# Storing each weight tile as two blocks of half rows in an 8-core encoder-layer kernel

## The chip, the cores and the metric

One Trainium2 chip, 8 cores, each running the same program on its own 32 of the 256 tokens. The metric is the device time of the slowest core, in microseconds (us). The cores exchange nothing: every core loads all dense weights from its own copy in HBM, and gathers its own expert rows.

## The reference

```python
h = rmsnorm(x); p = h @ W_in                    # 2048 -> 2048 (gMLP) + 832 (latents)
A = gmlp_mixer(z_a)                             # gelu, rmsnorm, masked mixing over positions
B = mla_mixer(c_q, c_kv, k_rope)                # latent attention: w_uq, w_ukv, 8 heads
x = x + concat(A, B) @ W_out                    # 2048 x 2048
xb = rmsnorm(x)                                 # PEER: product-key experts
q = xb @ w_q                                    # 2048 x 2048
# per token and head: top 16 of 128 x 128 key pairs, gate = softmax of their scores
x = x + sum_k gate_k * gelu(u[expert_k] . xb) * v[expert_k]   # 8 heads x 16 experts of 16384
```

All arrays are float32. Each dense weight is used once per core; each expert row (2048 numbers, 8192 bytes) is fetched because a token picked it.

## The kernel before, in words

The kernel streams everything through one SBUF buffer, `ring`, of 14 slots of 128 partitions x 2048 float32 (1 MiB each, 8192 bytes in a partition). The uses of the ring are numbered in one order: 8 tiles of `w_lat` (rows of 6656 bytes), 4 of `w_uq` (6144), 2 of `w_ukv` (8192), 16 of `w_z`, 16 of `w_out`, 16 of `w_pq` (8192 each), and then 63 whole expert gathers (32 of `peer_u`, 31 of `peer_v`) and one last `peer_v` gather cut into two sides of 4096-byte rows.

The SyncE queue (SP in the profile) issues all weight transfers in that order with `load` (L258 to L262). `load` waits until the matmuls of the tile that used the slot 14 uses earlier are done (semaphore `w_used`), and issues one transfer of 128 rows, one for each partition. Between them SP issues the small inputs, four pieces of `xt`, and `subkeys`. GpSimd (POOL) issues the gathers (L345), each of 128 rows of 8192 bytes picked by an index column; the first needs the indices of the first half of the heads (`idx_ready`).

TensorE works through the tiles in the same order (`quarters`, L682, for most; L704, L757, L770, L819 for the rest). The query projection takes 16 `w_pq` tiles: 8 for the first four heads, 8 for the last four. TensorE's queue holds, by hand: tiles 0 to 8, `turn_retrieval(0)`, tile 9, `key_scores(0)`, tiles 10 to 13, `spread_picks(0)` (L899), tiles 14 and 15. VectorE picks the top keys and pairs between `key_scores(0)` and `spread_picks(0)` (L589 to L637), then turns them to indices (L641, L642). The gather stage follows: for each of 32 tiles of picks VectorE makes dot products with the `u` rows (L660), ScalarE the gelu (L440), TensorE the weighted sum of the `v` rows (L943; L952 for the last one's sides), VectorE the last addition (L669).

```python
def load(n, src, width=D):
    if n >= SLOTS:
        sp.wait_ge(*freed(n - SLOTS))
    sp.dma_start(ring[:, n % SLOTS, 0:width], src).then_inc(slot_in[n % SLOTS], 16)
```

Of the kernel before, what the change touches and what calls it, by code (L numbers as in the profile page):

```python
# [26 lines left out]
P = 128  # L27
SEQ = 256
D = 2048
KD = D // P  # L30
# [4 lines left out]
HEADS = 8  # L35
NOPE, ROPE, QK = 128, 64, 192
HR = ROPE // 2
Q_RANK, KV_RANK = 512, 256
LAT = Q_RANK + KV_RANK + ROPE
KVC = KV_RANK + ROPE  # L40
GW = 1024
# [3 lines left out]
HALVES = 2  # L45
# [4 lines left out]
SIDES = 2  # L50
# [7 lines left out]
SLOTS = 14  # L58
N_LAT, N_UQ, N_UKV, N_Z, N_OUT, N_Q = KD // 2, Q_RANK // P, KV_RANK // P, KD, KD, KD
# [36 lines left out]
def build(nc, d, out):  # L96
    ctx = ExitStack()

    def sb(name, shape, dt=F32):
        return ctx.enter_context(nc.sbuf_tensor(name, shape, dt))  # L100

    def sem(name):
        return ctx.enter_context(nc.semaphore(name))

    with ctx:
        ring = sb("ring", [P, SLOTS, D])
# [111 lines left out]
        slot_in = [sem(f"slot_in{s}") for s in range(SLOTS)]  # L218
# [9 lines left out]
        def freed(n):  # L228

            if n < G0:  # L230
                return S["w_used"], n + 1
            what, tile = GATHERS[n - G0]
            return (S["dots"] if what == "u" else S["v_used"]), tile + 1
# [22 lines left out]
        @block.sync  # L256
        def _(sp):
            def load(n, src, width=D):  # L258
                if n >= SLOTS:

                    sp.wait_ge(*freed(n - SLOTS))
                sp.dma_start(ring[:, n % SLOTS, 0:width], src).then_inc(slot_in[n % SLOTS], 16)  # L262

            for n in range(N_LAT):
                if n < 4:
                    sp.dma_start(xt[:, 4 * n:4 * n + 4, :], d["xt"][:, 4 * n:4 * n + 4, :]).then_inc(xt_in[n], 16)
                if n == 0:
                    sp.dma_start(gains[:, :], d["gains"]).then_inc(S["gains_in"], 16)
                    sp.dma_start(quarter_rows[0:QUADS, :], d["quarter_rows"]).then_inc(S["quarter_rows_in"], 16)
                load(LAT0 + n, d["w_lat"][n], 2 * LAT)  # L270
                if n == 4:
                    sp.dma_start(consts[:, :], d["consts"]).then_inc(S["consts_in"], 16)
            for n in range(N_UQ):
                load(UQ0 + n, d["w_uq"][n], HEADS * QK)
            for n in range(N_UKV):
                load(UKV0 + n, d["w_ukv"][n])
            for n in range(N_Z):
                load(Z0 + n, d["w_z"][n])
            sp.dma_start(ws[:, :, :], d["ws"]).then_inc(S["ws_in"], 16)
            sp.dma_start(x_quad[:, :], d["x_quad"]).then_inc(S["x_quad_in"], 16)  # L280
            for n in range(N_OUT):
                load(OUT0 + n, d["w_out"][OUT_ORDER[n]])

            sp.wait_ge(S["w_used"], OUT0)
            sp.dma_start(subkeys, d["subkeys"]).then_inc(S["sub_in"], 16)
            for n in range(N_Q):
                load(Q0 + n, d["w_pq"][n])

            for side in range(SIDES):
                sp.wait_ge(S["y_ready"], side + 1)  # L290
                sp.dma_start(out[side], xn[:, side * SC:(side + 1) * SC]).then_inc(S["y_sent"], 16)
            sp.wait_ge(S["y_sent"], SIDES * 16)
# [742 lines left out]
```

## Time and profile before

| what | value |
|---|---|
| median of 3 runs | 419.86 us (419.69 to 419.97) |
| span of the profiled execution (slowest core, core 3) | 418.6 us |
| spans of the 8 cores in it | 414.9 to 418.6 us |
| moved by DMA | 133.82 MB, mean 320 GB/s |
| TensorE busy | 66% |
| VectorE busy | 36% |
| GpSimd busy | 17% |
| ScalarE busy | 9% |

The profiled execution is one run of its own; the span runs from the first to the last instruction of its slowest core, and the median of the timed runs is 1.3 us above it. In the profile one transfer appears as packets: one packet of a row's size for each row, and small packets of a few bytes that report a transfer's end (one for each of the 16 DMA engines).

### The profile page before, as it was taken

Reading aid. Unit: us, or ns where it says so; the run is one execution under the profiler, and the core shown is the slowest. Engines: PE = TensorE matmul, PEld = TensorE weight load, DVE = VectorE, ACT = ScalarE, POOL = GpSimd, SP = SyncE. Lnnn points to the kernel's source line nnn. Section 1 sums busy time; section 2 is a strip of 40 time slices with the busy share of each in tenths; the row PEclk is TensorE's granted clock in tenths of the full one; section 3 lists DMA queues with packets and bytes.
Section 4 is the critical chain, followed back from the end, with each engine's and each line's share of the span. In section 5 each row is a group of like instructions: output and inputs, shape, how many; then the busy total and the mean of one; then the engine's idle time right before and its main releaser. Section 6 shows DMA issues by size and latency. Waiting matters only on the chain. (4 is left out here: it accounts for less than half of the span.)

```text
span 418.6 us, 3606 instructions; the slowest of 8 cores (414.9 to 418.6 us)
## 1 busy us (share of the span) xinstructions
PE 277.5 (66%) x1439; PEld 88.8 (21%) x1439; DVE 151.8 (36%) x253; ACT 38.9 (9%) x91; POOL 70.5 (17%) x86
## 2 busy tenths in 40 slices
PE   3869699999985556457733864664664665564663
PEld 1435364463321002112211110110110110010110
DVE  2270333510032002802646574344334344424343
ACT  3220223121020001001011000000000000000000
POOL 1000200000030000000174343332322322330000
PEclk9989789997999555855555595566566555655575
DMA  7999999999999999999389999999999999999994
GB/s 192 307 329 332 337 346 338 328 335 336 335 333 341 338 336 326 334 333 341 145 242 323 337 341 333 333 346 330 337 332 327 342 339 340 333 333 321 346 332 178
DMA packets 19897, 133.82 MB, mean 320 GB/s; under 512 B 2340, under 2 KB 2852, under 8 KB 5288
## 3 DMA queue, kind: packets, MB, share of 16 engines
q1 hardware_dynamic: 10520, 66.47, 47.8%
q0 software_dynamic: 9360, 67.11, 47.6%
q8 instruction: 11, 0.18, 0.2%
q14 instruction: 6, 0.05, 0.0%
HBM read 133.32 MB, written 0.26 MB: 319 GB/s over the span
## 5 line engine op out<-in xcount | busy, mean ns | idle before, releaser
L660 DVE CUSTOM_DVE_ANT_0 sq<-ring,psum 128x2048 f32<-128x2048 f32 x32 | 73.2, 2287 | 91.4 <-PE psum L927 86.4
L943 PE MATMUL psum<-ring,coef 128*32 128x512 f32 x248 | 55.6, 983 | 70.3 <-DMA ring<-in_peer_v,idx 67.1
L927 PE MATMUL psum<-xt,ht 96*128 96x512 bf16 x128 | 56.7, 595 | 7.3 <-DVE dot L660 7.3
L345 POOL DMA_INDIRECT ring<-in_peer_u,idx x32 | 30.5, 953 | 156.3 <-DVE idx L642 83.1
L682 PE MATMUL psum<-ring,xt 128*32 128x256 f32 x256 | 28.0, 584 | 14.9 <-DMA ring<-in_w_pq 14.9
L345 POOL DMA_INDIRECT ring<-in_peer_v,idx x31 | 29.0, 936 | 30.8 <-PE psum L943 20.8
L819 PE MATMUL psum<-ring,ht 128*128 128x512 f32 x64 | 33.8, 652 | 0.0
L682 PE MATMUL psum<-ring,mixt 128*32 128x512 f32 x128 | 22.3, 799 | 11.8 <-DMA ring<-in_w_out 11.7
L927 PEld LDWEIGHTS psum<-xt,ht 96*128 96x128 bf16 x128 | 13.6, 128 | 70.9 <-issue 52.4
L943 PEld LDWEIGHTS psum<-ring,coef 128*32 128x32 f32 x248 | 6.7, 132 | 95.2 <-issue 80.7
L704 PE MATMUL psum<-ring,ht 128*128 128x320 f32 x64 | 24.0, 502 | 0.0
L440 ACT ACTIVATE dot_act<-dot 128x1 f32<-128x1 f32 x32 | 6.5, 203 | 183.0 <-DVE dot L660 183.0
L682 PE MATMUL psum<-ring,ht 128*32 128x128 f32 (+1 forms) x256 | 18.1, 356 | 6.8 <-DMA ring<-in_w_lat 6.8
L456 DVE CUSTOM_DVE_ANT_0 sq<-sq 128x1024 f32<-128x1024 f32 x1 | 3.5, 3490 | 36.4 <-ACT sq L411 36.4
L682 PEld LDWEIGHTS psum<-ring,xt 128*32 128x32 f32 x256 | 9.1, 150 | 32.7 <-DMA ring<-in_w_pq 24.3
L819 PEld LDWEIGHTS psum<-ring,ht 128*128 128x128 f32 x64 | 11.6, 202 | 14.2 <-issue 14.2
L653 DVE TENSOR_SCALAR coef<-patterns,dot_act,gates 128x32 f32<-128x32 f32 x32 | 9.6, 300 | 11.0 <-DVE dot L660 10.3
L704 PEld LDWEIGHTS psum<-ring,ht 128*128 128x128 f32 x64 | 11.9, 207 | 6.7 <-issue 4.6
L568 DVE TENSOR_TENSOR x<-psum,x_quad 128x512 f32<-128x512 f32 x1 | 0.7, 692 | 29.4 <-PE psum L682 29.4
L682 PEld LDWEIGHTS psum<-ring,ht 128*32 128x32 f32 x256 | 5.2, 112 | 28.8 <-issue 19.0
L476 DVE TENSOR_TENSOR ht<-xt,gains 128x1024 f32<-128x1024 f32 x4 | 4.9, 1226 | 15.3 <-DMA xt<-in_xt 15.0
L589 DVE MAX8 sv<-sq 128x8 f32<-128x128 f32 x4 | 1.0, 286 | 25.9 <-ACT sq L433 25.9
(193 smaller groups left out, 191.0 us busy)
## 6 DMA issues: line engine op xcount, KB each, us to landing
ring<-in_w_z SPq DMA_DIRECT2D x16, 1024.0 KB, 30.7
ring<-in_w_out SPq DMA_DIRECT2D x16, 1024.0 KB, 27.9
ring<-in_w_pq SPq DMA_DIRECT2D x16, 1024.0 KB, 34.7
ring<-in_w_lat SPq DMA_DIRECT2D x8, 832.0 KB, 19.9
ring<-in_w_uq SPq DMA_DIRECT2D x4, 768.0 KB, 27.8
xt<-in_xt SPq DMA_DIRECT2D x4, 512.0 KB, 13.0
ring<-in_w_ukv SPq DMA_DIRECT2D x2, 1024.0 KB, 27.0
ht<-in_subkeys SPq DMA_DIRECT2D x1, 1024.0 KB, 33.8
```

The source lines that it names most:

```text
L345: G.indirect_dma_start(ring[:, (G0 + g) % SLOTS, :], None, d["peer_" + what], bass.IndirectOffsetOnAxis(idx[:, half, pair:pair + 1], 0)).t ...
L440: A(dot_act[:, n:n + 1], dot[:, n:n + 1], ACT.Gelu_apprx_tanh).then_inc(S["acts"], 1)
L456: return V.tensor_tensor_reduce(junk_, x, x, 1.0, 0.0, ALU.mult, ALU.add, st[:, cols])
L476: V.tensor_tensor(ht[:, ks, :], xt[:, ks, :], over(gain("mix")[:, ks], SEQ), ALU.mult).then_inc(S["ht_done"], 1)
L589: ins = V.max(sv[:, a, 0:8], sc[:, a, :])
L653: V.tensor_scalar(coef[:, n % 2, :], patterns[:, a:a + T], dot_act[:, n:n + 1], gates[:, half, pair:pair + 1], ALU.mult, ALU.mult).then_in ...
L660: V.tensor_tensor_reduce(junk, ring[:, use % SLOTS, :], psum[:, 4:8, :].rearrange("p b n -> p (b n)"), 1.0, 0.0, ALU.mult, ALU.add, dot[:, ...
L682: ins = MM(psum[T * j:T * (j + 1), b, 0:width], stationary, moving[:, j * width:(j + 1) * width], start=first, stop=last)
L704: ins = MM(bank[1 + b][:, 0:KVC], ht[:, k, b * P:(b + 1) * P], w[:, a * LAT + Q_RANK:(a + 1) * LAT], start=k == 0, stop=k == KD - 1)
L819: MM(bank[4 + m], ht[:, k, 0:P], w[:, GW + m * QC:GW + (m + 1) * QC], start=k == 0, stop=k == KD - 1)
L927: ins = MM(bank[4 + j], pick_row[0:PARTS * T, n % PAIRS].rearrange("p a n -> p (a n)"), x_rows[0:PARTS * T, QC * j:QC * (j + 1)], start=Tr ...
L943: ins = MM(psum[T * j:T * (j + 1), 2, :], coef[:, n % 2, :], w[:, :, j, :], start=n == 0, stop=n == TILES - 2)
```

## The change

Every dense weight tile, stored before as 128 rows of the full width, is stored as two blocks: 128 rows of the left half widths, then 128 rows of the right halves. `load` writes both halves of a partition to the same place as before, so each partition's bytes in the ring are the same as before, made of two rows instead of one. A transfer of a tile has 256 rows of 4096 bytes (3328 for `w_lat`, 3072 for `w_uq`) where it had 128. The gathers, `xt`, `subkeys` and the small inputs are unchanged, and so are all instructions of the other engines.

```diff
@@ load, on the SyncE queue
-                sp.dma_start(ring[:, n % SLOTS, 0:width], src).then_inc(slot_in[n % SLOTS], 16)
+                to = ring[:, n % SLOTS, 0:width].rearrange("p (a n) -> p a n", a=SIDES)
+                sp.dma_start(to, src.rearrange("a p n -> p a n")).then_inc(slot_in[n % SLOTS], 16)
@@ how the weights are stored
+    def halved(w):
+        return np.ascontiguousarray(w.reshape(w.shape[0], P, SIDES, -1).transpose(0, 2, 1, 3))
+
     shared = {
-        "w_lat": two(w_in[0][:, 2 * GW:], LAT),
-        "w_z": np.ascontiguousarray(w_in[0][:, :2 * GW]).reshape(KD, P, 2 * GW),
-        "w_uq": mla_w_uq[0].reshape(N_UQ, P, HEADS * QK),
-        "w_ukv": mla_w_ukv[0].reshape(N_UKV, P, D),
-        "w_out": w_out[0].reshape(KD, P, D),
-        "w_pq": np.concatenate([two(np.ascontiguousarray(w_pq[:, h]), GW) for h in range(HALVES)]),
+        "w_lat": halved(two(w_in[0][:, 2 * GW:], LAT)),
+        "w_z": halved(np.ascontiguousarray(w_in[0][:, :2 * GW]).reshape(KD, P, 2 * GW)),
+        "w_uq": halved(mla_w_uq[0].reshape(N_UQ, P, HEADS * QK)),
+        "w_ukv": halved(mla_w_ukv[0].reshape(N_UKV, P, D)),
+        "w_out": halved(w_out[0].reshape(KD, P, D)),
+        "w_pq": halved(np.concatenate([two(np.ascontiguousarray(w_pq[:, h]), GW) for h in range(HALVES)])),
```

## Rows read from the trace of the kernel before

**Rows 1.** All cores: span and mean granted clock of the slowest.

```profile
core 3: 418.6 us, clock 0.692
```

**Rows 2.** The page: rate in 40 slices, the DMA queues, the chain.

```profile
GB/s 192 307 329 332 337 346 338 328 335 336 335 333 341 338 336 326 334 333 341 145 242 323 337 341 333 333 346 330 337 332 327 342 339 340 333 333 321 346 332 178
...
q1 hardware_dynamic: 10520, 66.47, 47.8%
q0 software_dynamic: 9360, 67.11, 47.6%
...
DMA ring<-in_peer_v,idx 20%; PE psum L943 1%; PE psum L952 0%; DVE xn L669 0%; POOL ring L345 0%; POOLq L338 0%
```

**Rows 3.** Stretches of core 3: each engine's busy time, clock, DMA share, GB/s.

```profile
46.00:96.00 50.00, 46.88 (x269) 25.05 (x269) 17.09 (x39) 13.61 (x28) 2.88 (x8) 0.90 1.00 335
147.00:196.00 49.00, 29.43 (x228) 9.23 (x232) 12.43 (x11) 2.84 (x8) 0.00 (x0) 0.57 1.00 334
220.00:400.00 180.00, 103.56 (x352) 19.75 (x356) 82.45 (x107) 7.67 (x33) 51.83 (x55) 0.59 0.99 335
```

**Rows 4.** The stretch 28:44 on cores 3, 4 (highest rate), 5 (lowest).

```profile
28.00:44.00 16.00, 16.00 (x110) 7.99 (x109) 3.33 (x1) 0.00 (x0) 0.00 (x0) 0.91 1.00 337
...
28.00:44.00 16.00, 15.22 (x114) 8.28 (x112) 2.17 (x3) 0.48 (x2) 0.00 (x0) 1.00 1.00 342
...
28.00:44.00 16.00, 14.91 (x105) 7.82 (x103) 2.40 (x4) 0.90 (x3) 0.00 (x0) 0.96 1.00 330
```

**Rows 5.** DMA view, 46:96 then 28:44: packets; queue's packets, MB, share of 16 engines.

```profile
DMA packets 2298, 16.75 MB, mean 335 GB/s; under 512 B 256, under 2 KB 256, under 8 KB 258
...
q1 hardware_dynamic: 2294, 16.69, 99.3%
...
DMA packets 936, 5.39 MB, mean 337 GB/s; under 512 B 102, under 2 KB 110, under 8 KB 857
...
q1 hardware_dynamic: 935, 5.37, 99.7%
```

**Rows 6.** DMA view, 204.8:206.8 and 410:411.4: the ends of both stages.

```profile
DMA packets 20, 0.13 MB, mean 66 GB/s; under 512 B 4, under 2 KB 4, under 8 KB 4
...
q1 hardware_dynamic: 20, 0.13, 15.6%
...
DMA packets 149, 0.57 MB, mean 404 GB/s; under 512 B 19, under 2 KB 19, under 8 KB 141
...
q0 software_dynamic: 149, 0.57, 98.4%
```

**Rows 7.** DMA view, 14:27 and 407:412: stretches with rows of 4096 bytes.

```profile
DMA packets 894, 4.23 MB, mean 325 GB/s; under 512 B 100, under 2 KB 217, under 8 KB 894
...
DMA packets 354, 1.75 MB, mean 349 GB/s; under 512 B 39, under 2 KB 39, under 8 KB 243
```

**Rows 8.** DMA view, 200:210, core 3.

```profile
DMA packets 164, 1.12 MB, mean 112 GB/s; under 512 B 28, under 2 KB 28, under 8 KB 28
```

**Rows 9.** Timeline of core 3, 192 to 208: start, duration, engine, line, operation.

```profile
192.57 1.94 PE L682 MATMUL psum<-ring,xt 128*32 128x256 f32 x16 [0.50 <-DMA ring<-in_w_pq]
...
204.36 1.93 PE L682 MATMUL psum<-ring,xt 128*32 128x256 f32 x16 [0.53 <-DMA ring<-in_w_pq]
...
205.32 0.29 DVE L637 TENSOR_TENSOR picks<-gate,patterns 128x128 f32<-128x128 f32 x1
...
206.23 1.04 PE L899 MATMUL psum<-patterns,picks 128*128 128x16 f32 x4
...
207.89 1.15 POOL L345 DMA_INDIRECT ring<-in_peer_u,idx  x1 [83.05 <-DVE idx L642]
```

**Rows 10.** SP's issues by tile (ns min/median/max), and its waits.

```profile
L262 SPq DMA_DIRECT2D ring<-in_w_out x16: 327/328/4090, 79.8 to 122.8; - x16
L262 SPq DMA_DIRECT2D ring<-in_w_pq x16: 1277/2641/7740, 128.2 to 175.7; - x16
...
SPq L262 <- PE psum L682: 67.8, 35, 4.7
```

## The prediction

> **What bounds the kernel now.** I read the cores first: the profiled execution ended on core 3 after 418.6 us [rows 1], 1.3 us below the median of 419.86 us. I make every sum on core 3 and add the difference to the 419.86. Then the page's slices [rows 2]: the rate stands at 326 to 346 GB/s from the third slice on, except at about 199 to 220 us. Two stages of nearly equal bytes stand on either side of that hole: 66.47 MB from the SP queue (the weights) and 67.11 MB from the GpSimd queue (the gathers), each with 48% of the time of the 16 DMA engines. The chain that ended last is a gather, then a few short steps. Then stretches of both stages [rows 3]: 335, 334 and 335 GB/s with a DMA share of 0.99 to 1.00, while TensorE is busy 29.43 of 49 us in the later weight tiles. So both stages are paced by DMA, and what links them is the chain of the hole.
>
> That chain [rows 9]: the matmuls of w_pq tile 9 start at 192.57, on the tile's landing; the key scores and VectorE's picking of keys follow and end at 205.32 + 0.29 = 205.61. L899 follows at 206.23, having also waited for tile 13's matmuls (204.36 + 1.93 = 206.29, an end that is modelled). The indices are then made, and the first gather is issued at 207.89. Tile 9's landing plus 15.3 us is thus the first gather, and tile 13 would hold it from the other side. Both are landings of weight tiles, so the change can move the end through the landings alone. The 418.6 - 207.9 = 210.7 us behind the first gather have no changed transfer in them, and I leave them as they are.
>
> **The question in numbers.** The tiles are 8 + 4 + 2 + 48 = 62, of 128 rows each: 7936 rows become 15872. They hold 8 x 832 + 4 x 768 + 50 x 1024 = 60,928 KiB, 62.4 MB, which take 62.4 / 335 = 186 us at the rate of now. Each of the 16 engines gets 7936 / 16 = 496 rows more. One per cent of the rate is 1.9 us; 0.2% of the kernel's time, about what a measurement of it tells from no change, is 0.84 us and so 0.45% of the weight rate.
>
> **What a row costs when nothing disturbs it.** Two ends of stages show it [rows 6]. From 204.8 to 206.8 only a straggler or two still move weights: 20 packets, 4 of them small, in 15.6% of 32 engine-us = 4.99 us. A small packet is worth some 9 ns (my estimate: the two windows give nearly the same answer for any value between 0 and 20), so 16 rows of 8192 bytes take 4.95 us, 0.310 us each. From 410 to 411.4 the last gather's sides move: 149 packets in 98.4% of 22.4 = 22.04 us; 19 are small, 149 - 141 = 8 have 8192 bytes and the other 122 have 4096. (22.04 - 8 x 0.310 - 0.17) / 122 = 0.159 us each. Two half rows take 0.318 where one row takes 0.310: 8 ns for each added row, 2.6%. Fully exposed that is 496 x 8 ns = 4.0 us. As full-time rates these are 16 x 8192 / 0.310 = 423 GB/s and 16 x 4096 / 0.159 = 412 GB/s.
>
> **What a row costs in company.** In 46:96 the queue moves 2294 - 256 = 2038 rows in 99.3% of 800 = 794 us [rows 5]: 0.389 us for a row, 0.079 more than alone. The engines' own pace is therefore not the limit at 335 GB/s; each spends a fifth of its busy time waiting for something all share. Sequential weight tiles and gathers of rows picked at random run at the same 335 [rows 3], as if a common cap held. At a cap the added 8 ns comes out of the 79 ns of waiting and costs nothing. That is the cover; where the waiting belongs to each row or each byte instead, the cover is gone and the price is the 4.0 us.
>
> One stretch weighs the two. 28:44 moves mostly rows of 6144 and 6656 bytes [rows 5]: 935 - 102 = 833 rows of 5.37 MB, 155 rows for each MB against 2038 / 16.69 = 122 in 46:96. Exposed, 33 rows more at 8 ns would add 0.27 us to the engine time of a MB. Seen: 99.7% of 256 / 5.37 = 47.5 against 794 / 16.69 = 47.6 us per MB. The overhead is absorbed there, though the cores scatter from 330 to 342 GB/s in that stretch [rows 4], so a third or half of it could hide in the scatter. I take a tenth of 4.0 us, +0.4 us, near the end that this row speaks for, and keep 0 and +4.0 as the bounds.
>
> The Trainium skill ("DMA: Bandwidth & Descriptors", Why small descriptors are slow) speaks against the change: a fixed 3 cycles for each packet beside one cycle for each 32 bytes. An estimate by it is 2 x 131 cycles against 259, 1.2% of an undisturbed row pair, or 496 x 3.6 ns = 1.8 us where nothing hides it; the row's 8 ns would give 4.0 us.
>
> **SP's issues.** An issue of 128 rows takes 327 ns at least [rows 10]; the longer ones are held up by a full queue. With 256 rows I bound it by 327 and twice that, 654 ns. A tile moves in 1.05 MB / 335 = 3.1 us, so even the upper value is covered five times over. Only ahead of a filled queue is there no cover: at the very start a tile of w_lat in front of the second xt piece may cost 0 to 0.3 us; behind the third piece of data the queue hides it. I take 0. Waiting behind these instructions on SP are only further transfers. SP waits 67.8 us in 35 waits for slots [rows 10], yet the share stays at 1.00, so data is queued deep enough.
>
> The last w_pq issue starts at 175.7 [rows 10] and the last tile lands near 209, so some 7 to 9 tiles are queued. If the queue holds a number of rows rather than of bytes, it will hold half: 4 tiles, 12 us of work. The engines do not run dry by that, and slots free in the same order as now. Cost 0.
>
> **Sum.** 419.86 + 0.4 for the rows + 0 for SP's issues and the queue = 420.3 us.
>
> **Rivals.**
> - Exposed rows: the per-row time adds up instead of vanishing in the waits. For it: the 79 ns of waiting are uneven, and an engine on its own pace gains nothing from the cap. Against it: 28:44. Price +0.8 to +4.0 us, at most 423.9.
> - Rows of 4096 bytes meet the shared limit worse, for instance because one engine jumps between two blocks 512 KiB apart. For it: 14:27, with a part of xt's 4096-byte rows in it, ran at 325 GB/s [rows 7], though after a cold start and with rows 16 KiB apart. At 325 for the weights: 62.4 / 325 - 62.4 / 335 = +5.7 us, 425.6; it decides once the rate is under 333.5.
> - The other side, faster: shorter rows share the common limit better, and the cap rises. For it: the last 5 us, with two thirds of the data rows at 4096 bytes, ran at 349 GB/s [rows 7], and the best core reached 342 with rows of 6144 and 6656 [rows 4]. Against it: in 407:412 engines were finishing and neighbours were too, which makes room by itself. At 342 the weights take 3.8 us less, 416.1; at 349, 7.5 us less, 412.4. It decides from 336.5 GB/s on.
> - A shallower queue keeps the engines closer together. After 200 us 1.12 MB are still to come [rows 8]; on 16 engines at 335 that is 3.3 us, but the last tile lands near 209, because a few engines are behind. If tiles 9 and 13 land with half of that lag, the first gather is up to 3 us earlier, 416.9.
> - Nothing changes because the issuing hardware joins the halves again. The two halves lie 512 KiB apart in HBM, so I give it little. Time 419.9.
>
> The Trainium skill ("DMA: Bandwidth & Descriptors", iDMA fabric — 4 AXI ports for 8 engines, asymmetric across TPBs) has both cores of a pair loading with 4 KiB rows at about 702 GB/s in total. By that, as an estimate, 351 for each core would save 62.4 / 335 - 62.4 / 351 = 8.5 us and give 411.4; the rows with 8192 bytes here show 335, and this is the third rival carried to its end.
>
> **How the numbers follow.** Hidden at the cap, my forecast: 0.46 (0.39 within 0.2%, 0.05 slower, 0.02 faster). Exposed rows 0.20 (0.19 slower, 0.01 same). Worse sharing 0.09, slower. Better sharing 0.14, faster. Closer engines 0.08 (0.07 faster, 0.01 same). Halves joined 0.03, same. Together faster 0.23, same 0.44, slower 0.33. The likeliest case's own range is 419.3 to 421.2. The range that should hold the time 8 times in 10 is 413.5 to 425.5: it takes in the exposed rows and the closer engines whole, and most of the two sharing cases; left out are the ends past 349 and under 325 GB/s.
>
> **What would show each step.** The SP queue has some 18,460 packets, and 15,872 weight rows of half the length: the halves aren't joined. 46:96 and 147:196 read 334 to 336 GB/s: the cap holds; 328 would be the exposed rows (0.389 us becoming 0.397 for each pair), 325 or less worse sharing, 342 or more better. Rows of 4096 bytes average 0.194 us in 46:96. The shortest issue on SP is at most 0.66 us; the last w_pq issue starts later than 175.7, near 190, if the queue counts rows. The first gather is issued at 207.9 + 0.4 us, and the stretch behind it stays 210.7 us. The prediction is wrong if the weight rate leaves 333.5 to 336.5, or if the time from the first gather to the end moves by over 0.8 us.

## The result and the profile after

The changed kernel took 424.54 us (median of 4 runs, 423.78 to 424.70) against 419.92 us for the kernel before (419.69 to 420.37): a ratio of 1.0104, 95% interval 1.0086 to 1.0121. It is 1% slower, clear of the 0.2% that the measurement can tell. The profiled execution ended on core 4 after 422.9 us.

The page's slices and queues after the change, in answer to [rows 2]; the queue lines are packets, MB and share of 16 engines:

```profile
GB/s 197 293 311 329 324 341 322 332 317 332 326 323 336 337 332 322 329 331 333 208 224 311 334 335 327 344 331 335 333 341 332 336 336 333 332 340 325 339 329 166
...
q1 hardware_dynamic: 18456, 66.47, 48.2%
q0 software_dynamic: 9360, 67.11, 47.3%
```

The SP queue moves the same 66.47 MB in 18456 packets where it had 10520: the 7936 added rows, and nothing joined the halves again. The slices before the hole hold 311 to 341 GB/s where they held 326 to 346.

The stretches of core 4, as in [rows 3], and its DMA view of 46:96, as in [rows 5]:

```profile
46.00:96.00 50.00, 46.66 (x270) 25.06 (x271) 17.16 (x40) 13.92 (x28) 2.88 (x8) 0.90 1.01 327
147.00:196.00 49.00, 30.25 (x224) 9.18 (x224) 12.28 (x10) 2.29 (x6) 0.00 (x0) 0.54 1.00 328
220.00:400.00 180.00, 101.16 (x347) 19.39 (x348) 82.61 (x116) 7.48 (x32) 54.16 (x58) 0.59 0.99 333
```

```profile
DMA packets 4232, 16.36 MB, mean 327 GB/s; under 512 B 247, under 2 KB 247, under 8 KB 4228
...
q1 hardware_dynamic: 4228, 16.30, 100.1%
```

Both weight stretches fell by 2%, at a DMA share that stays at 1.00. As the mean of the eight cores 46:96 went from 336.2 to 328.4 GB/s, 147:196 from 335.4 to 328.8. The engines are no idler; their bytes take longer.

SP's issues (ns min/median/max, first and last start), as in [rows 10]:

```profile
L263 SPq DMA_DIRECT2D ring<-in_w_out x16: 472/2894/6926, 89.9 to 135.5; - x16
L263 SPq DMA_DIRECT2D ring<-in_w_pq x16: 627/3022/6457, 141.1 to 190.4; - x16
```

The last w_pq issue starts at 190.4 instead of 175.7, and the median from issue to landing of w_pq fell from 34.7 to 23.4 us: fewer tiles stand in the queue, as if it counted rows. It still never ran dry.

The link to the gathers in the timeline of core 4, as in [rows 9]:

```profile
194.13 1.75 PE L683 MATMUL psum<-ring,xt 128*32 128x256 f32 x16 [0.23 <-DMA ring<-in_w_pq]
...
206.29 0.29 DVE L638 TENSOR_TENSOR picks<-gate,patterns 128x128 f32<-128x128 f32 x1
207.37 1.93 PE L683 MATMUL psum<-ring,xt 128*32 128x256 f32 x16 [1.85 <-DMA ring<-in_w_pq]
209.23 1.04 PE L900 MATMUL psum<-patterns,picks 128*128 128x16 f32 x4
...
210.90 1.15 POOL L346 DMA_INDIRECT ring<-in_peer_u,idx  x1 [86.97 <-DVE idx L643]
```

VectorE's picks are ready at 206.29 + 0.29 = 206.58, but L900 starts at 209.23, behind tile 13, whose matmuls wait for their landing until 207.37. Tile 13 held it by 0.6 us before and by 2.6 us here. The first gather is issued at 210.90, 3.0 us later than in [rows 9], and the stretch behind it is 212.0 us against 210.7. As means of the eight cores the two moved from 206.0 to 209.2 and from 210.5 to 211.8 us. The second of these had no reason in the change; the repeats below settle it.

### The profile page after: what moved, and what is told of

Read it like the earlier page. It is cut to its first block and busy times, and to the rows that moved or that the text cites. A ratio compares the mean times of both kernels' runs of the same rounds, so it can differ in the third digit from the quotient of the medians.

```text
span 422.9 us, 3606 instructions; the slowest of 8 cores (418.1 to 422.9 us)
## 1 busy us (share of the span) xinstructions
PE 276.8 (65%) x1439; PEld 88.6 (21%) x1439; DVE 151.6 (36%) x253; ACT 38.9 (9%) x91; POOL 70.2 (17%) x86
## 3 DMA queue, kind: packets, MB, share of 16 engines
q1 hardware_dynamic: 18456, 66.47, 48.2%
## 5 line engine op out<-in xcount | busy, mean ns | idle before, releaser
L820 PE MATMUL psum<-ring,ht 128*128 128x512 f32 x64 | 32.8, 636 | 0.0
L683 PE MATMUL psum<-ring,mixt 128*32 128x512 f32 x128 | 23.6, 846 | 13.6 <-DMA ring<-in_w_out 13.6
L820 PEld LDWEIGHTS psum<-ring,ht 128*128 128x128 f32 x64 | 11.4, 198 | 13.6 <-issue 13.6
L654 DVE TENSOR_SCALAR coef<-patterns,dot_act,gates 128x32 f32<-128x32 f32 x32 | 9.6, 300 | 10.9 <-DVE dot L661 10.2
L683 PEld LDWEIGHTS psum<-ring,mixt 128*32 128x32 f32 x128 | 3.6, 127 | 30.0 <-DMA ring<-in_w_out 23.9
## 6 DMA issues: line engine op xcount, KB each, us to landing
ring<-in_w_pq SPq DMA_DIRECT2D x16, 1024.0 KB, 23.4
ht<-in_subkeys SPq DMA_DIRECT2D x1, 1024.0 KB, 23.4
```

The lines of the kernel that those rows point to most:

```text
L654: V.tensor_scalar(coef[:, n % 2, :], patterns[:, a:a + T], dot_act[:, n:n + 1], gates[:, half, pair:pair + 1], ALU.mult, ALU.mult).then_in ...
L683: ins = MM(psum[T * j:T * (j + 1), b, 0:width], stationary, moving[:, j * width:(j + 1) * width], start=first, stop=last)
L820: MM(bank[4 + m], ht[:, k, 0:P], w[:, GW + m * QC:GW + (m + 1) * QC], start=k == 0, stop=k == KD - 1)
```

## The experiments

In these runs, made on three chips, the kernel before itself took 414.3 to 414.8 us, less than in the first measurement, so every ratio is against the kernel before run beside it on the same chip. Rates and first gathers are compared among these runs, though the chips differ. Theory 1 below says that each added row costs its engine 8 to 9 ns that nothing hides; theories 2 to 4 are its rivals, and each is told where it is tested.

**Halves side by side.** 

> Half rows as in the changed kernel, but the two halves of a partition lie side by side in HBM with 256 bytes between them, so no engine jumps between blocks 512 KiB apart. Theory 1 (each added row costs about 8 ns of engine time that nothing hides): 496 added rows an engine as before, so 424 to 425 us and 328 GB/s in 46:96. Theory 2 (the jump between blocks makes HBM slower): 420 us and 335 GB/s.

```diff
-        return np.ascontiguousarray(w.reshape(w.shape[0], P, SIDES, -1).transpose(0, 2, 1, 3))
+        w = w.reshape(w.shape[0], P, SIDES, -1)
+        return np.concatenate([w, np.zeros(w.shape[:3] + (64,), np.float32)], axis=3)
...
-                sp.dma_start(to, src.rearrange("a p n -> p a n")).then_inc(slot_in[n % SLOTS], 16)
+                sp.dma_start(to, src[:, :, 0:width // SIDES]).then_inc(slot_in[n % SLOTS], 16)
```

419.56 us against 414.34, ratio 1.0130 (1.0112 to 1.0148); 46:96 at 329.2 GB/s, mean of the cores. The loss stays without the jump between blocks, so theory 2 falls.

**Quarter rows.** 

> Each tile in four blocks of quarter rows (2048 bytes mostly): 3 x 496 = 1488 more rows an engine than the kernel before. Theory 1, by 8 to 9 ns a row: 12 to 13 us in the weight stage, 432 to 433 us, about 314 GB/s in 46:96. Theory 2 (the jumps): the engine jumps at every row as in the changed kernel, so near 425 us. If the first gather moves by 12 us and the stretch behind it is again longer by 1 us or more, the gather stage has a part of its own in the loss.

```diff
-                to = ring[:, n % SLOTS, 0:width].rearrange("p (a n) -> p a n", a=SIDES)
+                to = ring[:, n % SLOTS, 0:width].rearrange("p (a n) -> p a n", a=2 * SIDES)
...
-        return np.ascontiguousarray(w.reshape(w.shape[0], P, SIDES, -1).transpose(0, 2, 1, 3))
+        return np.ascontiguousarray(w.reshape(w.shape[0], P, 2 * SIDES, -1).transpose(0, 2, 1, 3))
```

427.68 us, ratio 1.0328 (1.0310 to 1.0347), which by the ratio is 13.6 us for 1488 added rows an engine. The first gather comes at 215.1 us (mean of the cores), 14.0 us later than in the repeat of the kernel before below; the stretch behind it is 208.2 us, no longer than there. Its DMA view of 46:96, core 5:

```profile
DMA packets 7979, 15.89 MB, mean 318 GB/s; under 512 B 244, under 2 KB 252, under 8 KB 7975
```

The loss is three times that of the changed kernel, and so is the number of added rows; a fixed cost of splitting a tile would not give that.

**Rows of 16384 bytes.** 

> The other direction: 40 of the 62 tiles (w_z, w_out, the first 8 of w_pq) go in pairs, each pair one transfer of 128 rows of 16384 bytes into two neighbouring slots. 20 x 128 / 16 = 160 rows fewer an engine. Theory 1: 160 x 8 ns = 1.3 us earlier, less what the coarser landings cost; 418.6 to 419.5 us, about 340 GB/s in 46:96. Theory 3 (8192 bytes is enough, a cap of 335 holds above it, and only rows shorter than that fall under it): 335 GB/s, 419.9 us or somewhat more for the coarser landings.

```diff
+            def load_pair(n, src):
+                sp.wait_ge(*freed(n + 1 - SLOTS))
+                sp.dma_start(ring[:, n % SLOTS:n % SLOTS + 2, :].rearrange("p a n -> p (a n)"), src).then_inc(slot_in[n % SLOTS], 16)
...
-            for n in range(N_Z):
-                load(Z0 + n, d["w_z"][n])
+            for n in range(0, N_Z, 2):
+                load_pair(Z0 + n, d["w_z"][n // 2])
```

(w_out and the first half of w_pq likewise; both tiles of a pair wait on the semaphore of its first slot.) 412.79 us against 414.34, ratio 0.9963 (0.9949 to 0.9977): faster, by 1.5 us for 160 rows fewer an engine. 46:96 runs at 341.6 GB/s. Core 5:

```profile
DMA packets 1285, 17.03 MB, mean 341 GB/s; under 512 B 140, under 2 KB 198, under 8 KB 223
```

So 335 GB/s was no cap, and theory 3 falls. The gain shows in the timed runs and in the rate, not in the first gather of this profile (201.4 against 201.1 us in the repeat below, on another chip); one execution a side can't place 1.5 us, so where the gain arises is not shown.

**The same pairs in rows of 8192 bytes.** 

> The control of the long rows: the same pairs of tiles in one transfer of 2 MiB each, but with rows of 8192 bytes (two for each partition, from two blocks 1 MiB apart). Theory 1 and theory 3: rows as before, so 335 GB/s and 419.9 us, or up to 1 us more for the coarser landings. Theory 2 (jumps between blocks slow HBM): under 333 GB/s and 421 us or more.

```diff
-                sp.dma_start(ring[:, n % SLOTS:n % SLOTS + 2, :].rearrange("p a n -> p (a n)"), src).then_inc(slot_in[n % SLOTS], 16)
+                sp.dma_start(ring[:, n % SLOTS:n % SLOTS + 2, :], src.rearrange("a p n -> p a n")).then_inc(slot_in[n % SLOTS], 16)
```

414.31 us, ratio 0.9989 (0.9976 to 1.0002), 46:96 at 338.5 GB/s: no measurable change. Larger transfers of the same rows give nothing that can be told, the longer rows do; jumps of 1 MiB cost nothing that can be told either.

**Both kernels again.** 

> The kernel before once more, for a profile on the same chip as the changed one below. It settles how much of the longer stretch behind the first gather in the profile of the changed kernel (mean of the cores 211.8 against 210.5 us) belongs to the change. Both theories: weight rate 335 to 339 GB/s, stretch behind the first gather within 0.5 us of that of the next run.

> The changed kernel once more. If the loss lies in the weight stage alone, the first gather comes 4 to 5 us later than in the kernel before on this chip and the stretch behind it is the same within 0.5 us. If the gather stage has a part in it, that stretch is 1 us or more longer again.

The changed kernel took 419.24 us against 414.76, ratio 1.0111 (1.0094 to 1.0129). Means of the cores: the first gather at 201.1 and 206.6 us, the stretch behind it 208.8 and 209.0 us. In this pair, on one chip, the whole loss lies ahead of the first gather, so I put the 1.3 us of the first pair of profiles down to scatter and not to the change. DMA views of 46:96, core 1 of each:

```profile
DMA packets 2351, 16.89 MB, mean 338 GB/s; under 512 B 264, under 2 KB 281, under 8 KB 297
```

```profile
DMA packets 4330, 16.71 MB, mean 334 GB/s; under 512 B 254, under 2 KB 258, under 8 KB 4327
```

**Half of the engines.** 

> The kernel before with each weight tile issued as 120 and 8 partitions instead of 128, meant to keep the weight stage on 8 of the 16 DMA engines (share about 0.5); rows of 8192 bytes as before. If the 79 ns that a row waits in company come from a limit that the engines share, half of the engines meet little of it: 0.31 to 0.33 us a row, 200 to 211 GB/s, some 510 to 530 us in all. If they belong to each engine's own way of working, 0.389 us a row, 168 GB/s, some 600 us.

> The same on 8 engines with the half rows of the changed kernel: 992 added rows for each of the 8 engines. Theory 1, a cost of 8 to 9 ns on the engine itself: 8 to 9 us more than the run on 8 engines with whole rows. Theory 4, a cost that arises only where the shared limit is reached (HBM serves shorter rows worse): 0 to 2 us more.

```diff
-                sp.dma_start(ring[:, n % SLOTS, 0:width], src).then_inc(slot_in[n % SLOTS], 16)
+                for ps in (slice(0, 120), slice(120, P)):
+                    sp.dma_start(ring[ps, n % SLOTS, 0:width], src[ps]).then_inc(slot_in[n % SLOTS], 16)
```

512.34 us (497.04 to 516.38) with whole rows, 519.91 us (518.65 to 525.69) with half rows. The premise, that 8 engines would carry the weights, failed. DMA view of 60:100 of the first, core 2:

```profile
DMA packets 1290, 9.00 MB, mean 225 GB/s; under 512 B 193, under 2 KB 193, under 8 KB 195
...
q1 hardware_dynamic: 1288, 8.97, 94.7%
```

The share of 16 engines is 0.95, not 0.5 (0.97 with half rows, at 224 GB/s on core 5), and a row takes 0.947 x 640 / 1095 = 0.55 us. So nearly all engines were busy at a slower pace. Each engine reports the end of its part of a transfer by one small packet; 193 of them for 1095 / 128 = 8.6 tiles are 22.6 a tile, which by my estimate fits 15 engines for the 120 rows and 8 for the other 8. Why a row takes longer there is not known, and the two runs decide nothing between the theories.

**Half rows in the gathers.** 

> The kernel before, with its weights in whole rows, but each of the 63 whole expert gathers issued as two gathers of rows of 4096 bytes (POOL issues 126 instead of 63, about 1.2 us each, 152 us of the 208 us stage). 504 added rows an engine. Theory 1 (8 to 9 ns for each row, whatever the queue and the order of the addresses): 4.3 us and half a microsecond for the added small packets, all behind the first gather, so 1.1% to 1.3% slower, about 331 GB/s in 230:390. Theory 4 (only the weight tiles' regular addresses suffer): no loss beyond 0.5 us.

```diff
-                G.indirect_dma_start(ring[:, (G0 + g) % SLOTS, :], None, d["peer_" + what],
-                                     bass.IndirectOffsetOnAxis(idx[:, half, pair:pair + 1], 0)).then_inc(rows_in[g % SLOTS], 16)
+                for side in range(SIDES):
+                    G.indirect_dma_start(ring[:, (G0 + g) % SLOTS, side * D // SIDES:(side + 1) * D // SIDES], None,
+                                         d["peer_" + what].rearrange("e (a n) -> (e a) n", a=SIDES),
+                                         bass.IndirectOffsetOnAxis(idx_side[:, half, side, pair:pair + 1], 0)).then_inc(rows_in[g % SLOTS], 16)
```

(`idx_side` holds twice the index plus the side.) 435.09 us, ratio 1.0525 (1.0477 to 1.0573), four times what the rows were to cost. The rate of cores 0 to 3 carries the row's part: they move 329 to 330 GB/s in 230:330 where the kernel before moves 338 (the same in the run of long rows to the end, on the chip of this run), 131 / 329 - 131 / 338 = 0.398 - 0.388, so 0.010 us more for each 8192 bytes, by my estimate 1 ns of it for the added small packets. The time does not fit it. The stretch behind the first gather was to grow from 209 us by 5; cores 0 to 3 have 215 to 219, cores 4 and 6 have 215, and the slowest, 5 and 7, 231. On cores 4 to 7, and on none of the others, VectorE stands idle where the profile names no instruction that releases it. Core 5, in 230:330 (us in all, times, longest):

```profile
DVE sq L664 <- remote: 30.7, 4, 12.2
```

What VectorE waits for there was not found. These waits alone don't explain the slow cores either: over its whole run core 4 has 58.4 us of them and core 5 has 62.7, and core 4's stretch is one of the shortest.

**A silent neighbour.** 

> The kernel before, but the cores with odd numbers give indices out of range to their 63 whole expert gathers, which are then skipped; so behind the first gather the even cores gather beside silent neighbours. Left out: the odd cores' expert part. If the 0.077 us that a row of 8192 bytes waits in company come from what two neighbouring cores share, the even cores move 400 to 423 GB/s (0.31 to 0.33 us a row); if they come from the core's own engines, 338 GB/s as before.

> The two edits together: odd cores' whole gathers skipped, even cores gather with rows of 4096 bytes. Theory 1: engine time of a pair of half rows is 8 to 9 ns more than that of a whole row in the run before this one (0.318 against 0.310 us where nothing waits). Theory 4 (the added cost arises at the shared limit): the same added cost would be absent here and present in the gathers of half rows with both neighbours active. POOL's 4 issues a tile, 4.8 us, may pace the stage, so the engine time of a row counts, not the rate.

```diff
-                V.tensor_copy(idx[:, half, :], bank[0][:, 0:PAIRS]).then_inc(S["idx_ready"], 1)
+                V.tensor_scalar(idx[:, half, :], bank[0][:, 0:PAIRS], quiet[:, 0:1], None, ALU.add).then_inc(S["idx_ready"], 1)
...
+                                     bounds_check=NKEYS * NKEYS - 1, oob_is_err=False)
```

(`quiet` holds 0 on even cores and 1e6 on odd ones, so the odd cores leave out their whole gathers.) 374.42 and 421.62 us; these times mean little, and in the second cores 4 to 7 have long waits of VectorE of the same kind as above. The even core 0 is what counts. The stretch 230:330, first with whole rows on cores 0 and 1, then with half rows on core 0:

```profile
230.00:330.00 100.00, 65.45 (x268) 12.62 (x264) 58.66 (x67) 4.47 (x22) 44.22 (x45) 0.72 1.01 421
...
230.00:330.00 100.00, 59.18 (x336) 13.24 (x336) 72.41 (x83) 5.73 (x28) 48.52 (x50) 0.97 0.07 11
```

```profile
230.00:330.00 100.00, 70.23 (x260) 12.80 (x252) 57.50 (x64) 4.26 (x21) 76.54 (x78) 0.60 1.03 408
```

Beside a silent neighbour (11 GB/s) the core moves 421 GB/s, what a row alone had promised (423). The 8192 bytes take 131 / 421 = 0.311 us there and 131 / 338 = 0.388 in company: the 0.077 us of waiting come from the odd cores. Whether a core shares with its neighbour alone or with all cores is not separated here. The run of half-row gathers above speaks for the neighbour: in 245:265 core 5 fell to 247 GB/s while core 4 rose to 359 and cores 0 to 3 stayed at 325 to 328. Cores 4 and 5 of that run:

```profile
245.00:265.00 20.00, 11.21 (x36) 1.90 (x36) 9.68 (x10) 0.61 (x3) 11.71 (x13) 0.53 1.01 359
...
245.00:265.00 20.00, 12.21 (x62) 2.50 (x60) 13.14 (x15) 1.02 (x5) 11.10 (x12) 0.83 0.82 247
```

With half rows beside a silent neighbour the rate is 408, 0.321 us: 10 ns more, where little waiting is left that could have hidden or caused it. The same 10 ns stand in the gathers of half rows in company. By cores 0 and 2 (408 and 407 GB/s) theory 4 falls. Cores 4 and 6 don't show the 10 ns: they moved 362 and 361 GB/s with half rows, where they had moved 421 with whole ones, at a DMA share of 0.95 to 0.96 that does not account for it; why is not known.

**Long rows to the end.** 

> The version with long rows carried to all 16 tiles of w_pq too: 48 of 62 tiles in rows of 16384 bytes, 192 rows fewer an engine than the kernel before. Theory 1: 192 x 8 to 9 ns = 1.6 us off the weight stage, but tiles 9 and 13 of w_pq, on which the first gather hangs, now land with their pair; tile 9 is the second of its pair anyway. 0.3% to 0.4% faster than the kernel before. If coarser landings cost more than the rows give, it is slower than the run with 40 such tiles (0.9963).

```diff
-PAIRED_Q = 8
+PAIRED_Q = 16
```

414.89 us against 414.48, ratio 1.0016 (0.9998 to 1.0034): the gain of the 40 long tiles is gone. The rate is as high (342.2 GB/s in 46:96, 341.1 in 147:196). The first gather comes at 202.7 us, mean of the cores, against 201.4 with 40 long tiles, but that was another chip: on this one it came at 201.9 to 203.1 us in the three runs above whose weights kept rows of 8192 bytes. Core 4's matmuls now start for two tiles at once, and wait 4.13 us before tiles 12 and 13, on which the first gather hangs:

```profile
197.20 3.51 PE L691 MATMUL psum<-ring,xt 128*32 128x256 f32 x32 [4.13 <-DMA ring<-in_w_pq]
```

With 40 long tiles core 4's matmuls waited 1.91 us before tile 12 and 1.34 us before tile 13. That these coarser landings cost what the rows gave back is likely and not shown. The version with 40 long tiles is the one that beats both kernels.

## Why the prediction missed its likeliest case

What held: the place (the weight stage through the landings of the w_pq tiles), the count (496 rows an engine), about the price of a row alone (8 ns from [rows 6]; 10 ns by core 0 of the silent-neighbour runs), the cover of SP's issues (shortest 472 ns for w_out, under 654), the queue that counts rows (190.4 for the last issue), the rate that the exposed rows would give (328), and the untouched gather stage. The forecast itself, 420.3 us with a range of its own of 419.3 to 421.2, missed. The measured 424.5 us lie inside the wide range only because that range took in the exposed rows, a rival with a chance of 0.20; even this rival's upper end, 423.9, was 0.6 us short. The range was right by its width, not by the mechanism that I thought likeliest.

What failed is the step of the cover: "At a cap the added 8 ns comes out of the 79 ns of waiting and costs nothing", of which I let a tenth through, +0.4 us. All of it came through, +4.4 us by the first measurement. By time each added row costs, with its sign (us by the ratio, times the kernel before of the same measurement):

| kernel | rows an engine | ratio | us | ns a row |
|---|---|---|---|---|
| changed, first measurement | +496 | 1.0104 | +4.4 | 8.8 |
| changed, again | +496 | 1.0111 | +4.6 | 9.3 |
| halves side by side | +496 | 1.0130 | +5.4 | 10.9 |
| quarter rows | +1488 | 1.0328 | +13.6 | 9.1 |
| 16384-byte rows, 40 tiles | -160 | 0.9963 | -1.5 | 9.6 |

The intervals of the ratios allow 7 to 10 ns a row for the changed kernel, 9 to 10 for the quarter rows and 6 to 13 for the long rows; the rates in 46:96 give 7 to 11 ns (7 between the two repeats on one chip). The same price, within these bounds, for rows of four lengths from 2048 to 16384 bytes leaves no cap at 335 GB/s that would hide it. Waiting for the neighbour is real but is no reservoir: it comes to 0.388 - 0.311 = 0.077 us for whole rows and, on core 0, to the same 0.398 - 0.321 = 0.077 us for half rows, so it does not shrink by what the shorter rows lose. Why a wait goes with the bytes and not with the time left over stays open; the runs show that it does, not why.

Two readings misled me. Equal rates of sequential tiles and random gathers looked like a cap; they say only that both have rows of 8192 bytes and the same company. And comparing 28:44 with 46:96 in one kernel hid the cost of shorter rows behind another difference between the stretches: in the repeats the kernel before runs 343.4 GB/s in 28:44 and 338.2 in 46:96 (means of the cores), although its rows are shorter there. The same stretch in both kernels shows it: 343.4 to 333.6 in 28:44, where a MB has the most rows, 338.2 to 332.5 in 46:96. I had named the scatter of the cores as a doubt and then weighed the row as proof. Two smaller readings were loose and change nothing: behind the hole two of the 40 slices are at 321 and 323 GB/s, under the 326 that I gave, and 794 / 2038 is 0.390 us, 0.080 more than alone.

The Trainium skill's 3 cycles for each packet ("DMA: Bandwidth & Descriptors", Why small descriptors are slow) had the right sign. The prediction's estimate from them, 1.8 us in all, is under half of the 4.4 us measured. The Trainium skill gives about 702 GB/s for a pair of cores that both load with 4 KiB rows ("DMA: Bandwidth & Descriptors", iDMA fabric — 4 AXI ports for 8 engines, asymmetric across TPBs), by my estimate 351 for each core. By that the kernel would have been faster; here the weight stretches with 4096-byte rows ran at 328 to 333 GB/s (means of the cores), under the 335 to 338 of 8192-byte rows, and the measurement decides.

By its own first sign the prediction was wrong: the weight rate was to stay within 333.5 to 336.5 GB/s and went to 328.4. The second sign, a stretch behind the first gather that moves by over 0.8 us, was too strict for one profile a side: it moved by 1.3 us, and by 0.1 us in the repeats.

## What to carry to other kernels

In a stage whose DMA engines are busy all the time, count rows as well as bytes: here each row cost its engine 9 to 11 ns by the times, on top of its bytes, and about as much with the odd cores silent. Fewer and longer rows gave time back with 40 long tiles and no longer with 48. Time spent waiting for something shared was no cover here; before costing something at nothing behind such a wait, ask whether the wait belongs to the bytes or is time left over. Compare the same stretch of two kernels, not two stretches of one.

## What the runs showed of the hardware

- With all cores gathering a core moved 338 GB/s; with the odd cores silent the even cores moved 421.
- Rows of 16384 bytes still run faster than rows of 8192: 341.6 against 338.5 GB/s in transfers of equal size.
- A tile issued as 120 and 8 partitions instead of 128 kept the engines' share at 0.95 and moved 225 GB/s on core 2 (217 to 290 on the eight cores in 46:96), where whole tiles move 338.
- With twice as many gathers of half rows VectorE stood idle for up to 12 us at a time on cores 4 to 7 and not on cores 0 to 3, for a reason that was not found.
